# Three state updates of the sample in one TensorE group over three PSUM banks

**Profile.** The page is one execution under the profiler, slowest core; times in us unless marked ns, Lnnn a source line. Parts: engine busy times, 40 slices in busy tenths (PEclk is TensorE's granted clock), DMA queues, the critical chain, the costliest instruction groups (busy, mean ns, idle before and its releaser), DMA issues.

```text
span 403.5 us, 8117 instructions; the slowest of 8 cores (399.5 to 403.5 us)
## 1 busy us (share of the span) xinstructions
PE 378.4 (94%) x2225; PEld 184.6 (46%) x2268; DVE 294.3 (73%) x643; ACT 228.7 (57%) x382; POOL 219.0 (54%) x314
## 2 busy tenths in 40 slices
PE   2789899998999989999999999999999999999994
PEld 2434354554544434444444444444444445455442
DVE  1555859967896495858586887878795969778757
ACT  3456559787840954747473645565554555763542
POOL 0454678998475556583828182736445272818410
PEclk9999999999999999999999999999999999999999
DMA  7999989998259975386564557867888564620202
GB/s 184 314 323 294 316 274 294 271 313 294 71 203 157 295 200 159 93 160 140 145 152 118 128 171 250 204 207 186 200 209 185 161 184 102 181 72 20 80 0 104
DMA packets 65658, 74.77 MB, mean 185 GB/s; under 512 B 38096, under 2 KB 45264, under 8 KB 65616
## 3 DMA queue, kind: packets, MB, share of 16 engines
q1 hardware_dynamic: 63312, 72.17, 62.3%
q0 software_dynamic: 2304, 2.10, 3.7%
HBM read 54.20 MB, written 13.63 MB: 168 GB/s over the span
## 4 chain that ended last, share of the span: by engine, by line
PE 54%; DMA 14%; DVE 12%; issue 7%; POOL 4%; SPq 4%; ACT 3%; DVEq 0%; POOLq 0%; ACTq 0%
PE ps_z L622 25%; PE ps_g L735 8%; PE ps_g L768 7%; DMA s_wgate<-w_in 3%; DMA s_ba<-w_in 3%; PE ps_g L729 3%; DMA s_ba<-w_gate 2%; DMA s_x<-x 2%; PE ps_g L784 2%; DVE s_ba L1451 2%; PE ps_z L592 2%; SPq L356 2%; DVE s_tmp L1427 2%; DVE s_stat L1410 2%; DMA s_stage<-st 1%
## 5 line engine op out<-in xcount | busy, mean ns | idle before, releaser
L622 PE MATMUL ps_z<-s_win,s_xt 128*128 128x512 bf16 x656 | 151.4, 379 | 1.1 <-ACT s_tmp L1081 0.3
L622 PEld LDWEIGHTS ps_z<-s_win,s_xt 128*128 128x128 bf16 x672 | 63.9, 98 | 71.9 <-issue 0.7
L768 PE MATMUL ps_g<-s_wgate,s_xt 128*128 128x512 bf16 x201 | 47.3, 379 | 0.4
L1712 POOL TENSOR_TENSOR s_stat<-s_stat 128x4 f32<-128x4 f32 x17 | 4.5, 263 | 69.5 <-DVE s_stat L1414 69.5
L735 PE MATMUL ps_g<-s_wout,s_xt 128*128 128x512 bf16 x155 | 35.4, 379 | 1.1 <-DMA s_xt<-s_kr 0.8
L1116 ACT ACT_TABLE_LOAD x27 | 34.6, 1283 | 0.5
L1141 ACT ACTIVATE s_ba<-ps_g 128x1024 f32<-128x1024 f32 x14 | 14.3, 1022 | 34.3 <-PE ps_g L768 34.3
L1461 DVE SCALAR_TENSOR_TENSOR s_ba<-s_ba,ps_g 128x1024 f32<-128x1024 f32 x15 | 18.3, 1218 | 17.9 <-ACT s_ba L1141 17.9
L768 PEld LDWEIGHTS ps_g<-s_wgate,s_xt 128*128 128x128 bf16 x208 | 19.6, 98 | 21.9
L1698 POOL TENSOR_TENSOR s_vh<-s_vb,s_cf 128x512 bf16<-128x512 bf16 x15 | 23.3, 1556 | 9.9 <-ACT s_vb L1072 9.9
L592 PE MATMUL ps_g<-s_win,s_xt 128*128 128x512 bf16 x103 | 26.4, 379 | 1.4 <-ACT s_win L1023 1.1
(11 more groups left out here) (236 smaller groups left out, 753.0 us busy)
## 6 DMA issues: line engine op xcount, KB each, us to landing
s_x<-x SPq DMA_DIRECT2D x16, 512.0 KB, 4.7
yp<-s_x SPq DMA_DIRECT2D x14, 512.0 KB, 3.5
s_stage<-w_in SPq DMA_DIRECT2D x13, 512.0 KB, 13.4
s_xst<-xT SPq DMA_DIRECT2D x13, 512.0 KB, 5.2
s_ba<-w_in SPq DMA_DIRECT2D x6, 512.0 KB, 13.4
s_wgate<-w_in SPq DMA_DIRECT2D x6, 512.0 KB, 13.0
s_stage<-st SPq DMA_DIRECT2D x10, 256.0 KB, 4.0
ss_out<-s_stage SPq DMA_DIRECT2D x10, 256.0 KB, 4.8
```

The source lines that it names most:

```text
L622: m = e.matmul(out=Z[n % 2], lhsT=T[p].A[:, k, :], rhs=win[:, k, nb * 512:(nb + 1) * 512], start=(k == 0), stop=(k == 7))
L768: m = e.matmul(out=bank, lhsT=c.A[:, k, :], rhs=wgate[:, k, n * 512:(n + 1) * 512], start=(k == 0), stop=(k == 7))
```

**Timings so far.**

| | us |
|---|---|
| median of 3 runs | 407.71 |
| profiled execution, its own time | 405.24 |
| its span, slowest core | 403.5 |
| PE busy | 378.4 (94%) |
| DVE busy | 294.3 (73%) |

**Task.**

```python
# z = rms_norm(x) @ w_in; q, k rotated; S decays by gamma per position
u = jnp.einsum('bnjhd,bnjhe,hj->bnhde', kc, vc, w_kv)      # state product
def step(s, u_n):
    return g_chunk * s + u_n, s                             # state update
s_final, s_prev = lax.scan(step, s0, jnp.moveaxis(u, 1, 0))
o_inter = jnp.einsum('bnihd,bnhde,hi->bnihe', qc, s_prev, w_q)
...
mix = jnp.concatenate([silu(sg) * gated_mlp, silu(rg) * group_norm(o)], -1) @ w_out
x = x + rms_norm(mix, norm_post)
x = x + sigmoid(x @ w_ple_gate) * (p @ w_ple_proj)
```

**Change tried.** The three state updates of a step form one group on G[4], G[3] and TT (an idle bank in the loop), before the scores. The state product of the prompt moves from G[3] to TT in all the loop's steps. On VectorE the first update of a step moves from before y to before the scores' mask, the third from G[3] to TT behind the second. The loads of the sample's states on GpSimd are all issued in steps 7 and 8, behind lnrs and rstd2.

```diff
--- before.py
+++ after.py
@@ -324,6 +324,10 @@
 
         T = [tile(p) for p in range(NPOS)]
         LAST = NPOS - 1
+
+        def ub(p):
+
+            return TT[:] if 4 < p < LAST else G[3]
 
         def gate_free(e, c):
 
@@ -646,8 +650,10 @@
 
                 c = T[p]
                 e.wait_ge(sem["vh"], p + 1)
+                if 4 < p < LAST:
+                    e.wait_ge(sem["S"], c.t)
                 for h in range(4):
-                    m = e.matmul(out=h4(G[3])[:, h, :], lhsT=c.KR[:, h * 128:(h + 1) * 128], rhs=c.VH[:, h * 128:(h + 1) * 128],
+                    m = e.matmul(out=h4(ub(p))[:, h, :], lhsT=c.KR[:, h * 128:(h + 1) * 128], rhs=c.VH[:, h * 128:(h + 1) * 128],
                                  start=True, stop=True)
                 m.then_inc(sem["u"], 1)
 
@@ -907,7 +913,7 @@
                 z(p, "k")
                 if p == 5:
                     e.wait_ge(sem["yg"], 3)
-                e.wait_ge(sem["S"], 1 + max(T[i].t for i in range(p) if not T[i].sample))
+                    e.wait_ge(sem["S"], 5)
                 ple(w, PAIR_B)
                 if p > 5:
                     gate_half(w, G[0], 0)
@@ -917,22 +923,21 @@
                 z(p, "v")
                 if p == 5:
                     mixtr(u)
-                if len(ups) > 0:
-                    e.wait_ge(sem["mixa"], u + 1)
-                    state_sample(ups[0], [G[4]])
                 z(p, "sv")
                 e.wait_ge(sem["th"], w + 1)
                 out(u)
                 e.wait_ge(sem["yg"], w + 1)
-                if len(ups) > 1:
-                    state_sample(ups[1], [G[4], G[3]])
+                if len(ups) > 0:
+                    e.wait_ge(sem["mixa"], u + 1)
+                    e.wait_ge(sem["S"], T[p].t)
+                    state_sample(ups[0], [G[4], G[3], TT[:]][:len(ups)])
                 scores(p, G[2])
                 if not T[p].sample and len(ups) < 2:
                     state(p)
                 z(p, "su")
                 if not T[p].sample:
                     if len(ups) > 0:
-                        e.wait_ge(sem["usd"], ups[min(1, len(ups) - 1)] + 1)
+                        e.wait_ge(sem["usd"], ups[0] + 1)
                     e.wait_ge(sem["mixa"], u + 1)
                     o(p, G[4])
                 z(p, "rg")
@@ -949,6 +954,7 @@
             z(p, "q")
             z(p, "k")
             gate(w, PAIR_A)
+            e.wait_ge(sem["S"], T[u].t + 1)
             qktr(p)
             e.wait_ge(sem["ot"], u + 1)
             sgu(u, G[4])
@@ -1390,7 +1396,7 @@
 
             def S(p):
                 c = T[p]
-                u = h4(G[3])
+                u = h4(ub(p))
                 e.wait_ge(sem["u"], c.t + 1)
                 if c.t == 0:
                     e.tensor_copy(out=Sst[:], in_=u).then_inc(sem["S"], 1)
@@ -1584,17 +1590,16 @@
                 bias(u, G[4])
                 mixa(u, G[4])
                 yg(w, PAIR_B)
-                if len(ups) > 0:
-                    usd(ups[0], G[4])
                 y(w)
                 ln(p)
                 if T[p].sample:
                     qm()
-                if len(ups) > 1:
-                    usd(ups[1], G[4])
+                if len(ups) > 0:
+                    usd(ups[0], G[4])
                 sc(p, G[2])
                 if len(ups) > 1:
-                    usd(ups[2], G[3])
+                    usd(ups[1], G[3])
+                    usd(ups[2], TT[:])
                 elif not T[p].sample:
                     S(p)
                 x1(u, PAIR_A)
@@ -1856,20 +1861,17 @@
                 if p > 5:
                     pT(p + 1)
                     vh(p)
+                lnrs(p)
+                rstd2(u)
                 if p == SPOS - 2:
 
                     e.wait_ge(d_y[4], 16)
                     e.wait_ge(sem["gate"], 10)
-                    for b in range(8, 11):
+                    for b in range(8, 12):
                         q_state(b)
                 if p == SPOS - 1:
-                    for b in range(11, 14):
+                    for b in range(12, 16):
                         q_state(b)
-                if p == SPOS:
-                    for b in range(14, 16):
-                        q_state(b)
-                lnrs(p)
-                rstd2(u)
                 if p == 5:
                     pT(6)
                 if p == SPOS - 3:
```

**Forecast.** It took TensorE to bound the steps that carry sample states. Of 2.0 us saved (1.6 and 0.36 us), 1.65 us (1.35 and 0.3 us) comes back, leaving 0.3 to 0.4 us: 407.4 us, range 405.2 to 409.6.

**Effect.** New time over old: 1.0123, so slower.

The changed kernel takes 412.61 us (median of 6 runs, 412.13 to 414.01), the kernel before 408.04 us beside it (6 runs): ratio 1.0123, 95% interval 1.0098 to 1.0148, so 4.6 us slower. Its profiled execution took 413.02 us.

A forecast was written before the change was run, and what follows sets the result against it.

The forecast's parts named there:

- 2.0 us saved: TensorE: about 1.6 us from the second update group leaving five steps, plus the 0.36 us gap before the sample's state products.
- 1.65 us given back: Gating product waits some 0.27 us in each of five steps, 1.35 us; a later DMA transpose adds perhaps 0.3 us.
- TensorE bounds the kernel where the change acts.: In steps carrying sample states, TensorE's matmuls follow almost without idle time; only gaps of 0.36 and 0.85 us show.
- The removed group saves 0.32 us a step.: Second group of four state-update matmuls on TensorE goes, 0.32 us start to start; five steps save about 1.6 us.
- The gap before the state products of the sample goes.: TensorE's 0.36 us gap, ended by a DMA, can go because the state loads are all issued one step earlier.
- The chain on VectorE is 0.80 us longer, with 0.53 us of slack, so 0.27 us of wait.: One more update before the retention output's rescaling delays the gating product some 0.27 us in five steps, 1.35 us.
- The step that already waited 0.85 us waits 0.3 us more.: Before the output projection, TensorE's 0.85 us wait for a DMA transpose grows by perhaps 0.3 us in that one step.
- The prediction's sentence for the slower side (late transposes, 411.7 us): DMA transposes before output projection and gate delayed the full 0.80 us in all five steps, 4 us in all: 411.7 us.
- The state product's bank and its wait are off the path.: The state product's bank and wait cost nothing, since the state update of the step before is long done by then.

**Why the prediction was wrong.**

The prediction was 407.4 us, with 405.2 to 409.6 us, from 2.0 us saved and 1.65 us given back. The kernel takes 412.6 us against 408.0 us. A step is the time the pipeline takes for one tile; the state updates stand in steps 10 to 15.

**The main cause** is where the third update and the add of y went, not what TensorE does. Grouping three updates puts one more of them, 0.80 us, into a stretch where VectorE is never idle, and it puts the residual add of y right behind the gated product, where it meets a tiny square on GpSimd. On a core without late transposes a step of 21.85 us became 22.49 us. With the square moved ahead it took 21.95 us, with the third update cut to one of its four heads 21.92 us, with both 21.42 us. So each costs about 0.5 us a step, and the removed matmul group saves 0.43 us; the kernel with both causes taken away took 408.5 us. On top of it came late DMA transposes: on three of eight cores the one before the output projection landed 1.5 us and more too late in each of four steps, on the other five the one before the gate behind step 15. With 128 extra waits at the start of TensorE's program in both kernels, which move its instruction loads away from these two, steps 9 to 15 cost 2.5 us more than before the change instead of 3.9 us (medians of the eight cores of one execution each). The kernels' own medians, 416.6 and 414.4 us, differ by 2.2 us instead of 4.6 us, within the noise of so few runs.

- *TensorE bounds the kernel where the change acts.* True of the kernel before, and in the end of too little use: VectorE stood only a quarter of a microsecond behind it.
- *The removed group saves 0.32 us a step.* It saves 0.43 us (21.85 to 21.42 us, measured with both causes taken away); what was read was the time between two starts, without the 0.1 us of gap ahead of the group.
- *The gap before the state products of the sample goes.* Right: none of the eight cores waits there, and step 9 takes 21.65 us on five of them instead of 21.9 to 22.7 us. But the sum took this gain for free. With the state loads issued earlier the transpose of the residual lands later in steps 7 and 8, and these two steps together take 42.66 us in the mean instead of 41.97 us, 0.7 us more. With the grouping alone undone, so with these loads kept, they take 42.57 us. No run moves the loads alone, so this is read from the traces and not tested.
- *The chain on VectorE is 0.80 us longer, with 0.53 us of slack, so 0.27 us of wait.* The mechanism was right and the slack mis-sized. In the changed kernel, from the end of the rescaling (322.30 + 1.36 = 323.66 us) to the gating product that waited for it (323.92 us) there are 0.26 us even with nothing in between. The slack was 0.53 - 0.26 = 0.27 us, and 0.80 us less this slack is a wait of 0.53 us a step, not 0.27 us. It is what was measured: 21.95 us a step with only the square moved ahead, 21.42 us with the third update cut as well.
- *Missing: the add of y moves into the square on GpSimd.* The prediction saw that the first update had stood ahead of the add of y, and took its leaving that place for free. The add then starts 0.07 us ahead of the square of rstd, which takes 1.21 us instead of 0.19 us; the block v of z (which ScalarE scales by the square), ScalarE's table load and gelu and the LayerNorm statistics follow 1 us later, and VectorE can't start the first update when the group is there. Placed ahead of another small operation, the group norm's epsilon, the square started 0.05 us before the add and took 0.19 us, and TensorE's wait before the retention output was gone. The Trainium skill, "SBUF — State Buffer", section "SBUF: two separate sides", says that VectorE and GpSimd share a pair of ports under an exclusive lock: a VectorE operation with two SBUF inputs and a GpSimd operation that reads SBUF exclude each other, and the second waits for the whole of the first. The trace agrees, as the square ends at 307.44 us and the add at 307.39 us, and the add's two inputs are in SBUF; the run with the exchanged order shows the epsilon taking 1.28 us in its place.
- *The step that already waited 0.85 us waits 0.3 us more.* This step failed by the most. TensorE used to reach the output projection 3.7 us after the issue of its transpose and now does so after 3.0 us. In steps 10 to 13 of three cores the transpose took 3.9 to 4.7 us, so TensorE waited 0.9 to 1.7 us each time, 5.1 us in all on the slowest core. In eleven kernels it took over 3.8 us 82 times in 528, each time with a 16 KB load of instructions starting 0.9 to 2.8 us behind its issue, and with no load near it never took over 2.97 us. A quarter of the state traffic changed nothing (413.7 us). The prediction's sentence for the slower side (late transposes, 411.7 us) came near the measured time, but by the wrong way: not every transpose is 0.80 us later, a few are 1.5 us and more later. The Trainium skill, "Runtime: NRT & Kernel Launch", section "Instruction fetch mechanics", says that an engine's instructions are refilled in blocks of 16 KiB, 256 instructions, over a DMA queue of its own. The trace agrees in the size: the packets of the instruction queue q8 have 16,384 bytes, and 128 more instructions at the start of TensorE's program moved them against the steps.
- *The state product's bank and its wait are off the path.* Right: with the grouping alone undone, and the new bank and its wait kept, the kernel took 408.4 us against 407.8 us of the kernel before beside it.

Argued and not shown: how the 4.6 us divide to the tenth. What is put down to the late transposes is a difference of two pairs of kernels whose start differs by 6 us, and the extra waits moved the instruction loads onto another transpose (that of the residual in step 10, which then landed after 4.3 to 6.0 us on seven cores), so it is no measure of a kernel without such meetings. Nor is a load behind the issue enough for the transpose before the gate behind step 15: with the square moved ahead, five cores had a load 2.3 to 2.7 us behind the issue, and it landed on time. Open stays why the blocks meet the transposes on three cores of the changed kernel and not on the other five: on the one kind a block starts 1.8 to 2.0 us behind the transpose's issue in each of steps 10 to 13, on the other from 1.3 us ahead of it to the moment of the issue, in steps 11 to 13. And core 0 of the profiled execution ended at 410.0 us with none of the late transposes before the output projection, as it was already at 213.3 us when step 9 began (core 3: 209.7 us).

**What to carry to other kernels.**

Merging small TensorE groups gains little where the work behind them then lands in one unbroken stretch of another engine, and the hand-off from VectorE to TensorE (here 0.26 us) has to come off a slack before it is spent. When an operation leaves a place, ask what its neighbour now meets: here an SBUF-to-SBUF add on VectorE stretched a 0.19 us square on GpSimd to 1.21 us, and exchanging two GpSimd operations took that wait away. Compare all cores before naming a cause: the time is that of the slowest, and in the profiled execution that was one of three on which DMA transposes came late.

**What the runs showed of the hardware.**

- A load of instructions can make a data transpose late. The transpose before the output projection lands after 2.45 us (median of 314 with no block near) and after 4.16 us (median of 78) when a 16 KB block of instructions starts 0.9 to 2.1 us behind its issue; in the late cases of the changed kernel that were looked at, one of 16 channels was late and fifteen were on time. Where the blocks fall depends on the count of TensorE's instructions ahead: a shift by 128 took 12 late landings of 48 to none, and made the residual's transpose of step 10 late on seven of eight cores instead.
- A 128x1 square on GpSimd took 1.21 us instead of 0.19 us when VectorE's 128x1024 add with two inputs in SBUF had started 0.07 us before it; started 0.05 us ahead of the add, it took 0.19 us.
- 128 waits that were already satisfied, on TensorE, at the start of the program, made the kernel before 5.8 us slower (408.68 to 414.44 us). Padding an instruction stream is not free.
- Twelve matmuls of 32 rows on three banks cost no more than eight on two or four on one: on core 3 they start at 310.38 us and the scores after them at 310.71 us, 0.33 us. In the kernel before it was 0.33 us for eight (308.23 to 308.56 us) and 0.32 us for four (302.24 to 302.56 us).
